# Low parts of split weights on VectorE in half blocks, V's normalisation inside the convolution, and modulation products between V's

**Profiler page.** The page is one execution under the profiler, slowest core; times in us unless marked ns, Lnnn a source line. Parts: engine busy times, 40 slices in busy tenths (PEclk is TensorE's granted clock), DMA queues, the critical chain, the costliest instruction groups (busy, mean ns, idle before and its releaser), DMA issues.

```text
span 966.8 us, 12758 instructions
## 1 busy us (share of the span) xinstructions
PE 826.2 (85%) x5318; PEld 652.1 (67%) x5322; DVE 510.6 (53%) x736; ACT 223.5 (23%) x316; POOL 164.0 (17%) x144
## 2 busy tenths in 40 slices
PE   4799999959849799969999799925999999888776
PEld 1589997739749689869888685824666666545432
DVE  2739999999996841560042356463233323222236
ACT  3532223111222303651122213110111111111003
POOL 1100000000094403241324000001222222121110
PEclk9899999979979989979999999855999999999889
DMA  9923420311311312354999841494799999999936
GB/s 345 303 52 89 131 87 0 109 44 44 88 44 54 93 35 55 88 219 119 332 324 323 278 130 66 153 418 177 318 367 377 414 418 406 367 409 412 365 131 241
DMA packets 100205, 203.56 MB, mean 211 GB/s; under 512 B 9533, under 2 KB 68261, under 8 KB 87856
## 3 DMA queue, kind: packets, MB, share of 16 engines
q1 hardware_dynamic: 82208, 160.28, 46.1%
q10 hardware_dynamic: 12416, 33.36, 9.0%
q0 software_dynamic: 5520, 9.06, 2.6%
HBM read 198.84 MB, written 14.84 MB: 221 GB/s over the span
## 4 chain that ended last, share of the span: by engine, by line
PE 56%; DVE 25%; DMA 8%; issue 3%; ACT 3%; POOL 2%; ACTq 1%; SPq 0%; DVEq 0%
PE PS L659 17%; PE PS L918 14%; DVE arena L1397 14%; PE PS L938 6%; PE PS L592 3%; DMA arena<-w_s 3%; PE PS L968 2%; POOL wLA L1823 2%; PE PS L774 2%; PE PS L897 2%; PE PS L800 2%; PE PS L804 2%; PE PS L809 2%; PE PS L853 1%; DMA arena<-w_o 1%
## 5 line engine op out<-in xcount | busy, mean ns | idle before, releaser
L1397 DVE SCALAR_TENSOR_TENSOR arena<-arena,VT 128x574 f32<-128x574 f32 x240 | 175.7, 815 | 0.0
L918 PE MATMUL PS<-arena 128*64 128x256 f32 (+1 forms) x1024 | 146.8, 407 | 25.8 <-issue 21.3
L1823 POOL TENSOR_TENSOR wLA<-arena,wHA 128x1024 fp32r<-128x1024 f32 x32 | 99.7, 3139 | 384.9 <-ACT wHA L1066 384.8
L659 PE MATMUL PS<-gH,wHA 128*128 128x272 f32 x576 | 123.3, 297 | 33.1 <-DVE wLA L1363 17.5
L918 PEld LDWEIGHTS PS<-arena 128*64 128x64 f32 (+1 forms) x1024 | 107.3, 155 | 58.1 <-issue 32.3
L659 PE MATMUL PS<-gL,wHA 128*128 128x272 f32 x576 | 122.3, 295 | 0.0
L659 PE MATMUL PS<-gH,wLA 128*128 128x272 f32 x576 | 122.1, 294 | 0.0
L659 PEld LDWEIGHTS PS<-gH,wHA 128*128 128x128 f32 x576 | 92.7, 194 | 35.1 <-issue 18.5
L659 PEld LDWEIGHTS PS<-gH,wLA 128*128 128x128 f32 x576 | 93.3, 194 | 0.0
L659 PEld LDWEIGHTS PS<-gL,wHA 128*128 128x128 f32 x576 | 93.1, 194 | 0.0
L1719 DVE TENSOR_TENSOR arena<-PS,arena 128x256 f32<-128x256 f32 x19 | 8.1, 425 | 133.9 <-ACT arena L1214 133.9
(11 more groups left out here) (292 smaller groups left out, 1111.2 us busy)
## 6 DMA issues: line engine op xcount, KB each, us to landing
arena<-w_gate SPq DMA_DIRECT2D x31, 1024.0 KB, 10.1
arena<-w_up SPq DMA_DIRECT2D x31, 1024.0 KB, 17.2
arena<-w_down ACTq DMA_DIRECT2D x27, 1024.0 KB, 14.7
arena<-w_in SPq DMA_DIRECT2D x40, 512.0 KB, 5.3
arena<-w_ada SPq DMA_DIRECT2D x8, 1024.0 KB, 17.7
vecs<-w_ada SPq DMA_DIRECT2D x4, 2048.0 KB, 10.1
arena<-w_ada SPq DMA_DIRECT2D x4, 2048.0 KB, 8.1
arena<-x_prompt SPq DMA_DIRECT2D x8, 512.0 KB, 6.3
```

What stands on the lines that cost most here:

```text
L659: last = pe.matmul(PS[:, bank + h, 0:H], w[:, k, :], part[:, k, h * H:(h + 1) * H], start=(k == 0 and n == 0), stop=(k == KT - 1 and n == 2))
L918: last = pe.matmul(PS[h * rows:(h + 1) * rows, 2, n * DE:(n + 1) * DE], hG[:, b, k * SLOTS + h * rows:k * SLOTS + (h + 1) * rows], buf[r][ ...
L1397: dve.scalar_tensor_tensor(out=total, in0=src, scalar=tap, in1=total, op0=ALU.mult, op1=ALU.add).then_inc(conv_step, 1)
L1823: pool.tensor_tensor(wL2[q % 2][:, m], WP[q % 2][:, m], wH2[q % 2][:, m], ALU.subtract).then_inc(gw_split, 1)
```

**Old kernel.**

| | before |
|---|---|
| median of 3 runs | 964.71 us (964.33 to 964.9) |
| the profiled execution, its time | 968.5 us |
| its span | 966.8 us |
| PE busy | 826.2 us (85%) |
| DVE busy | 510.6 us (53%) |
| ACT busy | 223.5 us (23%) |
| POOL busy | 164.0 us (17%) |
| moved by DMA | 203.56 MB, mean 211 GB/s |

**Computes.**

```python
def mixer_branch(h, conv_hist, w_in, b_in, conv_w, conv_b, ln_g, ln_b, w_a,
                 v_ln_g, v_ln_b, w_s, b_s, w_b, w_o):
    z = h @ w_in + b_in
    a = z[..., :2 * D_CONV]
    uv = z[..., 2 * D_CONV:2 * D_CONV + 2 * D_GMLP]
    gates = jax.nn.sigmoid(z[..., 2 * D_CONV + 2 * D_GMLP:])
    a = jax.nn.glu(a, axis=-1)
    a_full = jnp.concatenate([conv_hist.astype(a.dtype), a], axis=1)
    new_hist = a_full[:, -(CONV_WIDTH - 1):]
    a = jax.nn.silu(layer_norm(depthwise_causal_conv(a_full, conv_w, conv_b), ln_g, ln_b))
    y_a = a @ w_a
    uv = jax.nn.gelu(uv)
    u, v = uv[..., :D_GMLP], uv[..., D_GMLP:]
    v = layer_norm(v, v_ln_g, v_ln_b)
    y_b = spatial_gate(u, v, w_s, b_s) @ w_b
    merged = gates[..., :D_MODEL] * y_a + gates[..., D_MODEL:] * y_b
    return merged @ w_o, new_hist, v

def block(...):
    mod = (jax.nn.silu(c) @ w_ada + b_ada)[:, None, :]
    sh1, sc1, g1, sh2, sc2, g2 = jnp.split(mod, 6, axis=-1)
    h = modulate(rms_norm(x, g_norm1), sh1, sc1)
    m, new_hist, v = mixer_branch(h, conv_hist, ...)
    x = x + g1 * m
    h = modulate(rms_norm(x, g_norm2), sh2, sc2)
    x = x + g2 * hier_moe(h, w_rg, b_rg, w_re, b_re, w_gate, w_up, w_down)
    return x, new_hist, v
```

**Patch.**

- Every low part of U's, the gates' and the branches' weights is VectorE's, one half at a time (`low`), at set places: between taps, between steps of the norms, between merges. GpSimd's `low_gate` goes. Loads, high copies and products are signalled by halves too.
- V's moments come between the taps of `i` = 4, its normalisation ahead of the taps of `i` = 6, and the mixing with U (`mixed`) between those. They stood behind the convolution.
- The later modulations are computed in 24 blocks of 1 MB of weights (before: 12 of 2 MB) between V's products on TensorE, and their biases are added and stored there. They stood between the branch products.
- U's high part has its own buffer, filled by ScalarE during the gates; the modulations' rows and w_o are loaded at other places of the queue.

```diff
         eps = sb("eps", [P, 1])
         pick = ident[:, :].rearrange("p (q c) -> p q c", c=NSAMPLE)[:, :, 0:2]
...
-            wHV0 = place.enter_context(nc.sbuf_tensor("wHV0", [P, KT * BLK], F32R))[:, :].rearrange("p (k n) -> p k n", n=BLK)
+            parts = place.enter_context(nc.sbuf_tensor("parts", [P, KT * T], F32R))
+        wHV0 = parts[:, 0:KT * BLK].rearrange("p (k n) -> p k n", n=BLK)
+        uH = parts[:, :].rearrange("p (k t) -> p k t", t=T)
         wHV = [wHV0, wHV1]
...
         h2T = vecs[:, :].rearrange("p (k t) -> p k t", t=T)
-        AW = [vecs[:, 0:8 * BLK].rearrange("p (k n) -> p k n", k=2), view(O_S, 2, 4 * BLK)]
+        AW = [view(O_H + 4 * BLK * s, 4 * BLK) for s in range(2)]
...
-        NB, EARLY = 12, 3
+        NB = 3 * KT
...
             def unit_load(n, cols, src=w_in):
-                sp.wait_ge(w_used, n - 1)
                 for m in range(2):
-                    sp.dma_start(WP[n % 2][:, m], src[:, :, cols[m]:cols[m] + P]).then_inc(w_full[n % 2], 16)
+                    if m == 0 and n >= U_U + 2:
+                        sp.wait_ge(half_ps, n - U_U - 1)
+                    else:
+                        sp.wait_ge(w_used, n - 1)
+                    sp.dma_start(WP[n % 2][:, m], src[:, :, cols[m]:cols[m] + P]).then_inc(a_full[2 * (n % 2) + m], 16)
...
+            def load_mod(p):
+                g, k = p // KT, p % KT
+                src, c0 = (w_ada, (4 + 4 * g) * BLK) if g < 2 else (w_adaf, 0)
+                sp.dma_start(AW[p % 2], src[:, k, c0:c0 + 4 * BLK]).then_inc(mod_in[p % 2], 16)
...
+                if i == 6:
+                    load_mod(0)
+                    load_mod(1)
+                    load_bias(0)
+                    load_bias(1)
...
-                unit_load(U_U + n, [2 * D + (2 * n + m) * P for m in range(2)])
+            for p in range(2, NB):
+                sp.wait_ge(mod_ps, p - 1)
+                load_mod(p)
+                if p == 13:
+                    u_load(0)
+                    store_mod(0)
+                    load_bias(2)
+            u_load(1)
+            store_mod(1)
+            u_load(2)
+            u_load(3)
+            store_mod(2)
...
-            def load_mod(m):
-                g, k = m // 4, 2 * (m % 4)
-                src, c0 = (w_ada, (4 + 4 * g) * BLK) if g < 2 else (w_adaf, 0)
-                sp.dma_start(AW[m % 2], src[:, k:k + 2, c0:c0 + 4 * BLK]).then_inc(mod_in[m % 2], 16)
...
-            branch_load(0)
-            branch_load(1)
-            sp.wait_ge(gated, KT)
-            load_mod(0)
-            sp.wait_ge(w_used, U_YB)
-            load_mod(1)
-            load_bias(0)
-            load_bias(1)
-            for j in range(NGATE):
-                if j % 2 == 1 and j // 2 + 2 < 8:
-                    branch_load(j // 2 + 2)
-                if 3 <= j < 3 + NB - 2:
-                    sp.wait_ge(mod_ps, j - 2)
-                    load_mod(j - 1)
-                if j == 8:
-                    store_mod(0)
-                    load_bias(2)
...
-                    half_load(U_O, w_o, 0)
+            for q in range(6):
+                branch_load(q)
+            for p in range(2):
+                sp.wait_ge(mod_stored[p], (128, 64)[p])
+            sp.wait_ge(w_used, U_YA)
+            for s, rows in ((0, P), (1, NSAMPLE)):
+                sp.dma_start(g1b[s][0:rows, :], mod_vec(2, rows, s)).then_inc(mb_in, 16)
+                sp.dma_start(a2b[s][0:rows, :], mod_vec(4, rows, s)).then_inc(mb_in, 16)
+            branch_load(6)
+            branch_load(7)
+            sp.dma_start(gn2b, a["g_norm2"].to_broadcast([P, D])).then_inc(gn_in, 16)
+            for s, rows in ((0, P), (1, NSAMPLE)):
+                sp.dma_start(sh2b[s][0:rows, :], mod_vec(3, rows, s)).then_inc(mb2_in, 16)
+            half_load(U_O, w_o, 0)
             half_load(U_O + 1, w_o, BLK)
...
-            store_mod(2)
-            sp.wait_ge(dve_drained, KT + NGATE)
-            for s, rows in ((0, P), (1, NSAMPLE)):
-                sp.dma_start(sh2b[s][0:rows, :], mod_vec(3, rows, s)).then_inc(mb2_in, 16)
...
+            def ada(p):
+                b, g, k = p % 2, p // KT, p % KT
+                pe.wait_ge(mod_in[b], 16 * (p // 2 + 1))
+                if p == 0:
+                    pe.wait_ge(act_drained, Q_A + 8)
+                if p == 2 * KT:
...
+                for q in range(4):
+                    last = pe.matmul(PS[NSAMPLE * q:NSAMPLE * (q + 1), 6 + g % 2, :], cT32[:, k, :], AW[b][:, q * BLK:(q + 1) * BLK],
+                                     start=(k == 0), stop=(k == KT - 1))
+                last.then_inc(mod_ps, 1)
+
             pe.wait_ge(act_drained, Q_A + 7)
             pe.wait_ge(bias_split, 3)
+            piece = 0
             for g, (t, hf) in enumerate(V_ORDER):
-                bank, w = g % 8, WIDTH[t]
-                if g == 4:
-                    pe.wait_ge(act_drained, Q_A + 8)
-                if g >= 8:
-                    pe.wait_ge(v_gelu, g - 7)
+                bank, w = g % 6, WIDTH[t]
...
+                ada(piece)
...
+                for extra in range(2 if g in (0, 2, 4, 6) else 1):
+                    ada(piece + 1 + extra)
+                piece += 3 if g in (0, 2, 4, 6) else 2
...
-                    pe.wait_ge(w_low, U_LOW + 2 * n + m + 1)
-                    last = product_split(4 * b + 2 * m, wH2[b][:, m], wL2[b][:, m], gH, gL)
-                last.then_inc(w_used, 1)
+                    pe.wait_ge(half_low, 2 * n + m + 1)
+                    if n == 1 and m == 1:
+                        pe.wait_ge(mod_added, NSUM)
+                    product_split(4 * b + 2 * m, wH2[b][:, m], wL2[b][:, m], gH, gL).then_inc(half_ps if m == 0 else w_used, 1)
...
-                pe.wait_ge(gw_split, j + 1)
+                pe.wait_ge(half_low, H_G + j + 1)
...
-                last.then_inc(gate_ps if m == 0 else w_used, 1)
+                last.then_inc(half_ps if m == 0 else w_used, 1)
...
-            gate(2)
-            gate(3)
-            pe.wait_ge(conv_sum, 1)
-            pe.wait_ge(hist_copied, 2)
-            over_features(6, rstdc)
-            gate(4)
-            gate(5)
             for h in range(0, KT, 2):
                 if h == 0:
                     pe.wait_ge(v_norm, TT)
                 mix(h)
                 if h == 0:
-                    pe.wait_ge(centred, KT)
+                    pe.wait_ge(hist_copied, 2)
                 mix(h + 1)
-                gate(6 + h // 2)
-            for j in range(10, 13):
+                gate(2 + h // 2)
+            for j in range(6, 11):
+                gate(j)
+            pe.wait_ge(conv_sum, 1)
+            pe.wait_ge(dve_drained, KT)
+            over_features(6, rstdc)
+            for j in range(11, 15):
                 gate(j)
             pe.wait_ge(conv_sum, 2)
-            pe.wait_ge(dve_drained, KT)
...
-            for j in range(13, NGATE):
-                gate(j)
...
-                last.then_inc(mod_ps, 1)
-
-            pe.wait_ge(c_std, 1)
-            pe.wait_ge(centred, KT)
-            pe.wait_ge(gate_drained, NGATE)
-            pe.wait_ge(gated, KT)
+            gate(15)
+
             for j in range(NGATE):
                 q, m = j // 2, j % 2
-                pe.wait_ge(gw_split, NGATE + j + 1)
-                if j >= 2:
+                pe.wait_ge(half_low, H_Y + j + 1)
+                if j < 2:
+                    pe.wait_ge(gate_drained, NGATE - 1 + j)
+                else:
                     pe.wait_ge(dve_drained, KT + j - 1)
-                last = product_split(2 * m, wH2[q % 2][:, m], wL2[q % 2][:, m], yH, uL if j < KT else aL, j if j % KT == 0 else None)
-                last.then_inc(w_used if m == 1 else y_ps, 1)
-                if 3 <= j < 3 + NB:
-                    ada(j - 3)
...
-            def high_of(n):
-                full(act, n)
-                for m in range(2):
-                    act.activation(wH2[n % 2][:, m], WP[n % 2][:, m], ACT.Copy).then_inc(gw_high, 1)
+            def high(h):
+                b, m = h // 2 % 2, h % 2
+                half_full(act, h)
+                act.activation(wH2[b][:, m], WP[b][:, m], ACT.Copy).then_inc(half_high, 1)
...
+            act.wait_ge(v_var, 1)
+            act.activation(vsd[:, 0:4], mv[:, 0:4, 1], ACT.Sqrt, bias=eps[:, :])
+            act.activation(vsd[0:NSAMPLE, 4:5], mv[0:NSAMPLE, 4, 1:2], ACT.Sqrt, bias=eps[0:NSAMPLE, :]).then_inc(v_sd, 1)
...
+                    act.wait_ge(w_used, U_U + n + 1)
+                ins = act.activation(two(uT[:, j, :]), PS[:, 4 * b + 2 * m:4 * b + 2 * m + 2, 0:H], ACT.Gelu_apprx_tanh,
...
+                if j == 0:
+                    high(2)
+                high(j + 3)
...
-            def low_u(n):
-                for m in range(2):
-                    dve.wait_ge(gw_high, 2 * n + m + 1)
-                    dve.tensor_tensor(wL2[n % 2][:, m], WP[n % 2][:, m], wH2[n % 2][:, m], ALU.subtract).then_inc(w_low, 1)
+            def low(h):
```

(226 more changed lines are left out.)

147 lines of the change are left out of this document (49 added, 98 removed).

**Forecast.** TensorE's products were taken to bound the kernel from 245 to 555 us: V's stage to 235, then 150, 17, 5 and 100 give 507, with handovers 512 against 554.6; 42 us less gives 923 us (908 to 946, 8 in 10).

**Outcome.** New time over old: 0.9471, so faster.

| | before | after |
|---|---|---|
| median | 964.81 us (4 runs) | 914.5 us (4 runs, 912.64 to 916.77) |
| the profiled execution, its time | 968.5 us | 916.77 us |
| its span | 966.8 us | 915.0 us |
| PE busy | 826.2 us | 814.2 us |
| DVE busy | 510.6 us | 523.5 us |

The ratio is 0.9471, 95% interval 0.9438 to 0.9504: about 51 us less.

A forecast was written before the change was run, and what follows sets the result against it.

The forecast's parts named there:

- The modulations' move: 12 pairs of modulation products (1.85 us each, 22 us) go from between branch products into V's stage, where TensorE waited anyway.
- The term for V's stage: V's groups to 202 us, 24 modulation blocks of 0.93 us to 224, two-buffer transfers of 6.4 us to about 235.
- The terms behind it: On TensorE after V's stage: U's products and gates 150 us, mixings 17, histories and statistics 5, branch products 100.
- The 5 us for handovers: Some handovers on TensorE take its sum from 507 to 512 us, where the output projection begins.
- The reading of GpSimd: Seven GpSimd subtractions end 21.0 us of the chain of waits at 266 us; a half costs VectorE 1.13 us against 3.0.
- VectorE's load: Some 20 more subtractions (23 us), V's normalisation and mixing before the convolution's end, about 365 us; mostly hidden by gates until about 400.
- its way to be slower: VectorE waits inside taps for unreleased weights, TensorE for low parts; statistics 50 us late, with transfer contention 970 us; slower 0.05.

**Why the prediction was right on the time, and where it erred.**

The prediction was 923 us (908 to 946), faster with a chance of 0.93; the kernel took 914.5. It had counted TensorE's work from V's groups on and said that TensorE, once it no longer waits, would reach the output projection 42 us earlier. It came there at 502.3 instead of 554.6 us, 52.3 us earlier, and everything behind kept its length: the span fell by 51.8 us.

**The main cause.** TensorE stopped waiting. Between V's last group and the first branch product it was idle for 48.0 us of 219.4 before the change, and for 0.5 of 160.9 after it; the same products also took 11.0 us less, the granted clock being 1.00 of 2.4 GHz instead of 0.89 on average. No single part of the change does this: in the kernel before, with the wait of 14.2 us for GpSimd alone taken away, the next one grew from 6.1 to 10.8 us and the kernel gained 9.6 us. Undone one at a time in the changed kernel, the parts cost:

| undone alone | time | over the changed kernel |
|---|---|---|
| modulations between V's products | 933.75 us | 19.6 us |
| V's norm and mixing inside the convolution | 934.51 us | 19.4 us |
| low parts of gates and branches on VectorE | 923.99 us | 8.1 us |

Each cost is known to some 4 to 5 us. They sum to 47.1 us, with 51 us for the whole change, but that is no division of the gain among the parts, since one wait hides behind another. With the first and the third undone together 32.8 us go; the 27.7 of the two alone are not told apart from that.

**The modulations' move was read right.** The prediction said that their 22 us of products, taken out from between the branch products, fit where TensorE waits anyway. With them put back (and U's high part in a shared buffer again) the kernel took 933.75 us: V's stage was 42.9 us shorter, but the next stage was 22.0 us longer, with TensorE idle for 17.6 us of it, the branches lasted 33.2 us longer, and a wait of 7.0 us for the weights of the output projection followed.

**The term for V's stage was too small.** It was to end at 235 us, worked out from transfers of 6.4 us in two buffers; it ended at 244.8. The transfers' length was not the reason. A transfer took 4.9 us as the median, so by the prediction's own rule (each block holds one of two buffers for its transfer and its products) some 70 us of transfers stood against 80 us of work, and nothing would have been waited for. Yet TensorE waited 13.4 us. Four of its six waits, 8.2 us, came at the third of three blocks that stand close together: the first such third block had a buffer that came free at 148.4 us, with the block two before it, and its weights landed 4.9 us later, at 153.3. The other two, 5.2 us, came where U's first weights were loaded: one transfer beside them took 10.7 us, and the next was issued only behind them. TensorE's own work was also longer, 88.0 us for 80: the granted clock was 0.97 where it had been 1.00, and a block took about 1.0 us for 0.93.

**The terms behind it were too large.** U, gates, mixing and statistics were put at 172 us and took 160.9; the branches at 100 and took 96.6. A product of 48 matmuls takes 6.04 us where products follow one another (96.6 us for sixteen), not the 6.23 of the chain's pieces. The eight matmuls of a mixing were taken with 2.08 us from a stretch of lower clock; at the full clock they took 1.06. The 5 us for handovers weren't needed: TensorE waited 0.5 us. Together these are 19.5 us too much, against 9.8 too little in V's stage, and the difference is the 9.7 us by which the output projection began earlier than forecast (502.3 for 512). That the two errors went opposite ways is luck: with V's stage as short as forecast the kernel would have taken about 905 us (an estimate, 914.5 less 9.8), below the range.

**The reading of GpSimd was wrong.** The prediction took 21.0 us of the chain for seven subtractions of 3.0 us. It was one subtraction, where the median is 2.4 us: it began at 265.75 us beside VectorE's taps and ended 2.2 us after the last. A rate of 2.4 us would never have held up products of 6.0 us; what did was that GpSimd didn't get its subtraction done while the taps ran. The row's count, missing where a piece has one instruction, and the group's longest duration say so. The conclusion (take GpSimd out and this wait goes) was right: with only the first four low parts moved to VectorE in the kernel before, it took 956.53 us, 9.6 us less.

The Trainium skill, "SBUF — State Buffer", section "Who interferes with whom", says that a VectorE instruction with two inputs in SBUF contends with a GpSimd instruction that reads SBUF, because its second input comes through the shared read interface. The trace agrees: tap and subtraction both have two SBUF inputs, and one subtraction took 21.0 us for 2.4. The Trainium skill says on the same page, section "SBUF: two separate sides", that whichever of the two starts first has the shared ports for the whole instruction while the other blocks; here GpSimd was kept out over a whole row of taps of 0.8 us each.

**VectorE's load was hidden as forecast, but its sum was wrong.** The convolution was to end at about 365 us and ended at 363.9, with TensorE busy on gates until 405.6 (forecast: about 400), so the low parts, V's norm and the mixing cost the end nothing there. The prediction had put some 20 more subtractions (23 us) ahead of that end. There were 19 in all, 8 of which had been there before, so 13.7 us more; and between its instructions VectorE waited 31.7 us, for the modulations' products (10.1 us), for V's activations (7.0), for high parts (11.7) and for the mixing (2.9), for which the prediction had no term. These are waits inside the taps, of the kind that it feared as its way to be slower; here they cost nothing, as TensorE was idle for 0.5 us only. That 365 came out is luck. The prediction also gave V's norm inside the convolution no price of its own. With both other parts undone, what is left of the change (V's norm and mixing there, and the work in halves) still makes 18.2 us.

**What stays open.** The kernel with V's norm and mixing behind the convolution again loses 11.8 us of TensorE's time in four handovers between mixing and low parts that its own order brings. How much of the 19.4 us is the place of V's norm, and how much that order, wasn't separated; nor what the halves alone are worth, nor U's own buffer for its high part, which went back together with the modulations.

**What to carry to other kernels.**

Count the busiest engine's own work across the stages that a reordering joins, at the rate of an undisturbed stretch, and compare it with the time it takes now: here 219.4 us held 160.9 us of work, and several waits of 6 to 14 us had to go together, for when one of 14.2 us went the next grew (the wait for V's norm from 6.1 to 10.8 us) and 9.6 us were gained. Look in a critical row for the number of instructions and in its group for the longest duration: a single instruction at nine times the median (21.0 us for 2.4) is held by something, not slow. By these traces, don't put a subtraction that is waited for on GpSimd beside a long row of VectorE instructions with two SBUF inputs, unless VectorE pauses often. Check a stream through two buffers block by block, not by its mean rate: here transfers of 4.9 us kept up with the work on average, and 13.4 us were waited for them in a stage of 101.5 us.

**What the runs showed of the hardware that was not expected.**

- One GpSimd subtraction of 128x1024 took 2.4 us as median and 21.0, 18.2 and 37.0 us where it began beside an unbroken row of taps; each time it ended some 2 us after the row. With 54 taps in a row of 39.4 us it never got in.
- It goes the other way too: VectorE's additions of two SBUF inputs took 0.76 us alone and up to 2.8 us while GpSimd subtracted without a pause; the first seven behind the taps took 13.7 us before the change, 5.5 after.
- The clock of TensorE: in the stretch with 48.0 us of idle time, in pieces of up to 14.2 us, the granted clock was 0.89 on average, and the same products kept TensorE busy for 171.4 us instead of 160.4 at 1.00.
